# Time-mix of a two-block layer kernel: v centred in its transposition, and three pieces of work moved

### What is the reference?

```python
kk = heads(k * k_k)
kk = kk / jnp.maximum(jnp.sqrt(jnp.sum(kk * kk, axis=-1, keepdims=True)), 1e-12)
k = k * (1 + (a - 1) * k_a)
...
def step(state, inp):                       # state starts at 0
    r_t, w_t, k_t, v_t, kk_t, a_t = inp
    sa = jnp.einsum('bhvk,bhk->bhv', state, -kk_t)
    state = (state * w_t[:, :, None, :] + sa[..., None] * (kk_t * a_t)[:, :, None, :]
             + v_t[..., None] * k_t[:, :, None, :])
    y_t = jnp.einsum('bhvk,bhk->bhv', state, r_t)
...
mean = jnp.mean(y, axis=-1, keepdims=True)  # over the 64 channels of a head
var = jnp.mean(jnp.square(y - mean), axis=-1, keepdims=True)
y = ((y - mean) * lax.rsqrt(var + RW_GN_EPS)).reshape(B, S, RW_WIDTH)
y = y * lnx_w + lnx_b
bonus = (jnp.sum(r_h * k_h * r_k, axis=-1, keepdims=True) * v_h).reshape(B, S, RW_WIDTH)
return (y + bonus) * g
```

### What was edited?

- A constant `centre` (identity less 1/64 within a head) is added. v is turned by a matmul with it in place of the transpose. The head means of y, their subtraction and their two semaphores go; ScalarE squares y once its last part is added. TensorE no longer waits for that addition between the halves.
- In the r slots, `norm_sums` of k moves from behind the first slot to behind the first half of the second, and `norm_back` from behind the third slot to behind the fourth.
- In the mixing of r, the low part of the first half of slot n + 11 is taken between the subtraction and the four mixing steps; the second half stays behind them.
- In the inversion, the splits of slots n + 16, n + 17 and n + 18 on VectorE each stand one level later.

```diff
+    parts["centre"] = np.eye(P) - head / RW_N
...
-def shifted(c, dve, st, t, half, tiles, mu, mu_at, out, taken, split=None):
+def shifted(c, dve, st, t, half, tiles, mu, mu_at, out, taken, split=None, behind=None):
...
     st.did(dve.tensor_tensor(out[:, 0:tiles, :], z[:, 0:tiles, 0:256], z[:, 0:tiles, 1:257], ALU.subtract))
+    if behind:
+        lo_part(c, dve, behind, 0)
     for j in range(tiles):
...
         if b:
-            pe.wait_ge(S("yt_added"), 3)
             pe.wait_ge(S("gate_kept"), 6)
...
         for s in range(4):
-            products(c, pe, n + 5 + s, c.xa, t4(s), banks(c, 1, SEQ), BOTH, s == 0, s == 3)
-            if s == 0:
+            if s == 1:
+                products(c, pe, n + 6, c.xa, t4(1), banks(c, 1, SEQ), BOTH, False, False, halves=(0,), used=False)
                 pe.wait_ge(S("consts_rw_in"), 16)
                 pe.wait_ge(S("wa_taken"), b + 1)
                 pe.wait_ge(S("kk_squared"), b + 1)
                 norm_sums(c, pe, t, t["bon"], "kk_summed")
-            if s == 2:
+                products(c, pe, n + 6, c.xa, t4(1), banks(c, 1, SEQ), BOTH, False, False, halves=(1,))
+                continue
+            products(c, pe, n + 5 + s, c.xa, t4(s), banks(c, 1, SEQ), BOTH, s == 0, s == 3)
+            if s == 3:
                 norm_back(c, pe, t, t["bon"], 2 * b + 1)
...
-        for n_, (src, base) in enumerate(((t["bt"], 0), (t["kt"], 2), (t["v"], 4))):
+        for src, base in ((t["bt"], 0), (t["kt"], 2), (t["v"], 4)):
             for j in range(4):
                 for cc in range(2):
-                    m = pe.transpose(ps[:, base + j // 2, 128 * (2 * (j % 2) + cc):128 * (2 * (j % 2) + cc) + 128],
-                                     src[:, j, 128 * cc:128 * cc + 128], c.const("ident"))
+                    out = ps[:, base + j // 2, 128 * (2 * (j % 2) + cc):128 * (2 * (j % 2) + cc) + 128]
+                    part = src[:, j, 128 * cc:128 * cc + 128]
+                    if base == 4:
+                        m = pe.matmul(out, part, mask_of(t, "centre"), start=True, stop=True)
+                    else:
+                        m = pe.transpose(out, part, c.const("ident"))
             m.then_inc(S("turned_rw"), 1)
...
-        pe.wait_ge(S("yt_added"), 3 * (b + 1))
-        head_sums(t["yt"], 0, "means_done")
...
-        act.wait_ge(S("centred"), b + 1)
+        act.wait_ge(S("yt_added"), 3 * (b + 1))
         act.activation(t["sq"][:], t["yt"][:], ACT.Square).then_inc(S("centred_squared"), 1)
...
-        shifted(c, dve, st, t, 1, 4, "mu_rkv", 4 * b, t["r"], "rw_taken", n + 10)
-        split_lo(c, dve, n + 11)
+        shifted(c, dve, st, t, 1, 4, "mu_rkv", 4 * b, t["r"], "rw_taken", n + 10, n + 11)
+        lo_part(c, dve, n + 11, 1)
...
         kept_take(c, dve, t, 6 * b)
-        split_lo(c, dve, n + 16)
         for level in range(1, 6):
...
-            if level < 3:
-                lo_part(c, dve, n + 17, level - 1)
-            elif level < 5:
-                lo_part(c, dve, n + 18, level - 3)
+            if level == 1:
+                split_lo(c, dve, n + 16)
+            elif level < 4:
+                lo_part(c, dve, n + 17, level - 2)
+            else:
+                lo_part(c, dve, n + 18, level - 4)
...
-        dve.wait_ge(S("means_done"), b + 1)
-        dve.scalar_tensor_tensor(out=t["yt"][:], in0=half(0), scalar=-1.0 / RW_N, in1=t["yt"][:],
-                                 op0=ALU.mult, op1=ALU.add).then_inc(S("centred"), 1)
```

More of the change, by code:

```diff
@@ L74 @@
 CONSTS_RW = [("before", 64), ("upto", 64), ("after", 64), ("eye", 64), ("level0_t", 64)] + [
-    (f"level{n}", 64) for n in range(6)] + [("head_sel", 40)]
+    (f"level{n}", 64) for n in range(6)] + [("head_sel", 40), ("centre", 128)]
 def columns(table):
```

### Where does the old version spend its time?

One profiled execution on the slowest core, in us unless ns is written; L12 is line 12 of the kernel. 1 busy time (PEld: TensorE's weight loads), 2 busy tenths in 40 slices (PEclk: granted clock), 3 DMA queues, 4 the chain that ended last, 5 costly groups with the idle time before them and its releaser, 6 DMA issues.

```text
span 2543.9 us, 51922 instructions
## 1 busy us (share of the span) xinstructions
PE 2492.2 (98%) x22334; PEld 2423.1 (95%) x22334; DVE 1626.0 (64%) x1904; ACT 1180.9 (46%) x1631; POOL 135.8 (5%) x77
## 2 busy tenths in 40 slices
PE   7999999999999999999999999999999999999998
PEld 7999999999999999989998999999999999999987
DVE  6665667646545688478467555476666666666684
ACT  5444455544434563262345434455444444444463
POOL 0000000003500012032000000000000000000000
PEclk9999999999999999999999999999999999999999
DMA  6444444344555453242243555545555555555543
GB/s 230 149 161 153 148 148 159 128 161 166 180 184 183 166 209 134 85 164 103 84 170 112 183 218 183 189 163 183 192 187 182 189 190 181 186 192 183 200 180 132
DMA packets 59240, 425.59 MB, mean 167 GB/s; under 512 B 6592, under 2 KB 6720, under 8 KB 8544
## 3 DMA queue, kind: packets, MB, share of 16 engines
q1 hardware_dynamic: 58608, 421.71, 46.2%
q0 software_dynamic: 496, 1.82, 0.2%
HBM read 419.18 MB, written 4.33 MB: 166 GB/s over the span
## 4 chain that ended last, share of the span: by engine, by line
PE 88%; DVE 7%; ACT 2%; issue 1%; POOL 1%; DMA 0%; DVEq 0%; SPq 0%; POOLq 0%; ACTq 0%
PE banks L237 25%; PE banks L239 25%; PE banks L238 25%; DVE weights_lo_sb L200 2%; PE banks L291 1%; PE banks L2212 1%; PE banks L2211 1%; PE banks L2213 1%; PE banks L293 1%; PE banks L292 1%; PE banks L674 1%; PE banks L690 1%; PE banks L1328 1%; ACT weights_hi_sb L186 0%; POOL sums_sb L1084 0%
## 5 line engine op out<-in xcount | busy, mean ns | idle before, releaser
L237 PE MATMUL banks<-xa_hi_sb,weights_hi_sb 128*128 128x256 f32 (+1 forms) x4340 | 1237.1, 285 | 25.9 <-DVE xa_lo_sb L330 10.9
L239 PE MATMUL banks<-xa_hi_sb,weights_lo_sb 128*128 128x256 f32 (+1 forms) x4340 | 1225.0, 282 | 0.0
L238 PE MATMUL banks<-xa_lo_sb,weights_hi_sb 128*128 128x256 f32 (+1 forms) x4340 | 1223.0, 282 | 0.0
L200 DVE TENSOR_TENSOR weights_lo_sb<-raw_weights_sb,weights_hi_sb 128x1024 fp32r<-128x1024 f32 x786 | 939.3, 1240 | 270.5 <-ACT weights_hi_sb L186 264.6
L186 ACT CAST weights_hi_sb<-raw_weights_sb 128x1024 fp32r<-128x1024 f32 x786 | 778.6, 1047 | 569.2 <-DMA raw_weights_sb<-weights 568.9
L237 PEld LDWEIGHTS banks<-xa_hi_sb,weights_hi_sb 128*128 128x128 f32 x4340 | 816.7, 188 | 34.1 <-issue 20.8
L238 PEld LDWEIGHTS banks<-xa_lo_sb,weights_hi_sb 128*128 128x128 f32 x4340 | 819.4, 189 | 0.3
L239 PEld LDWEIGHTS banks<-xa_hi_sb,weights_lo_sb 128*128 128x128 f32 x4340 | 817.8, 188 | 0.0
L237 PE MATMUL banks<-xb_hi_sb,weights_hi_sb 128*128 128x256 f32 (+1 forms) x688 | 197.4, 287 | 2.9 <-DVE o_sb L933 2.0
L239 PE MATMUL banks<-xb_hi_sb,weights_lo_sb 128*128 128x256 f32 (+1 forms) x688 | 195.3, 284 | 0.0
L238 PE MATMUL banks<-xb_lo_sb,weights_hi_sb 128*128 128x256 f32 (+1 forms) x688 | 195.1, 284 | 0.0
(11 more groups left out here) (426 smaller groups left out, 2363.9 us busy)
## 6 DMA issues: line engine op xcount, KB each, us to landing
raw_weights_sb<-weights SPq DMA_DIRECT2D x393, 1024.0 KB, 4.8
h_sb<-h SPq DMA_DIRECT2D x4, 544.0 KB, 8.3
h_aside<-h_sb SPq DMA_DIRECT2D x1, 2176.0 KB, 11.3
h_sb<-h_aside SPq DMA_DIRECT2D x1, 2176.0 KB, 9.5
out<-y_sb SPq DMA_DIRECT2D x3, 512.0 KB, 2.7
conv_gate_sb<-ple_gain POOLq DMA_DIRECT2D x1, 512.0 KB, 4.4
conv_value_sb<-ple_gain POOLq DMA_DIRECT2D x1, 512.0 KB, 8.9
out<-y_sb SPq DMA_DIRECT2D x2, 256.0 KB, 3.1
```

Source lines behind the costliest of these rows:

```text
L200: dve.tensor_tensor(c.w_lo[n % RAW][:, half], c.raw[n % RAW][:, half], c.w_hi[n % RAW][:, half].bitcast(F32), ALU.subtract).then_inc(c.sem ...
L237: pe.matmul(out, w_hi[:, k, a], x_hi[:, tile, cols], start=begin, stop=False)
L238: pe.matmul(out, w_hi[:, k, a], x_lo[:, tile, cols], start=False, stop=False)
L239: done = pe.matmul(out, w_lo[:, k, a], x_hi[:, tile, cols], start=False, stop=end)
```

### How fast was the old version?

| | |
|---|---|
| time, median of 3 (lowest to highest) | 2545.41 us (2545.37 to 2545.63) |
| profiled execution: its time, its span | 2545.47 us, 2543.9 us |
| TensorE busy | 2492.2 us, 98% of the span |
| VectorE busy | 1626.0 us, 64% |
| ScalarE busy | 1180.9 us, 46% |
| GpSimd busy | 135.8 us, 5% |
| granted TensorE clock, mean | 0.998 |

### What was expected?

TensorE, busy for 98% of the span, was taken to set the end, with VectorE close behind in the k and r slots. 5.2 - 1.8 + 3.3 + 0.9 = 7.6 us less; expected 2538.2 us, range 2535.8 to 2541.2.

### What happened to the run time?

Change in run time: -0.28%.

The kernel after takes 2538.02 us (median of 9 runs, 2537.54 to 2538.82), the kernel before in the same session 2545.37 us. The ratio is 0.9972 (95% interval 0.9964 to 0.9981): 7.35 us less. The profiled executions differ by as much: spans of 2536.8 and 2543.9 us. TensorE stays busy for 98% of the span at a granted clock of 0.998.

A forecast was written before the change was run, and what follows sets the result against it.

The forecast's parts named there:

- new waits that it did not name: Place not given: some of the small gains should turn into other waits; no size given.
- k's norm and the split ahead of r's mixing: k and r slots: 1.4 us wait for squares and 1.0 us split wait per half go; together about 3.3 us less.
- the inversion: Level 1: the split of two halves leaves the path, up to 1.1 us of waits; counted as 0.9 us less.
- the means of y: End of each half: TensorE's wait for y's last addition and the head sums go, about 5.2 us in both halves.
- The doubled turn of v: Turn in each half: v's eight matmuls cost eight records more, about 0.9 us, or 1.8 us in both, given back.
- k's fourth slot: Ahead of this slot the k wait may partly return, its split reached no sooner, but hides behind the moved norm_back; no size.
- The other side: k and r slots paced by VectorE's splits, moved splits late for kept products, doubled v turn decides: about 2547 us.
- the loads of weights keep up: Weight loads keep up with the shorter queue, since they start as slots are used; no size given.

### Why was the prediction right in the time and wrong in one step?

The forecast was 2538.2 us and the kernel took 2538.0 us. That it came so close is partly luck: the terms added up to 7.6 us, and the forecast stood 0.4 us short of that for new waits that it did not name. The term for k's norm and the split ahead of r's mixing was 2.2 us too high, and that for the inversion 1.2 us too low.

**The main cause: the means of y left TensorE's queue.** The forecast priced the wait for the last addition to y and the head sums behind it at 5.2 us for the two halves (twice its 2.57 us is 5.1). Between the small matmuls behind the turn of v and the sums of squares, the time fell from 41.66 to 38.70 us in the first half and from 41.40 to 38.66 us in the second: 5.7 us. Of this the centring has 5.4 us: with the centring alone the two stretches took 38.94 and 38.67 us. The other 0.3 us, in the first half, is not the centring's. It is a wait of TensorE for an addition to y inside the scan, which was 0.72 us before and 0.71 us with the centring alone, but 0.34 us after and also with everything but the centring, where the stretch was 0.28 us shorter than before. With the centring alone the kernel took 2541.21 us, 4.3 us under the 2545.48 us of before; with everything else alone 2542.33 us. VectorE's freed operation has no part in it: with an unused operation of that size put back, 1.22 us long, the ratio to before stayed at 0.9972. (The wait for the head sums that stood ahead of that operation was not put back, so its share is not shown.)

**The doubled turn of v: right.** The forecast was 1.8 us given back, since in the trace an fp32 matmul has two records for each call and a transpose one. The turn grew from 2.62 to 3.54 us in each half, 1.84 us in both. With v turned by a plain transpose in the otherwise changed kernel, the stages were 1.82 us shorter. The Trainium skill, page "TensorE: Matmul & The Clock Gate", section "Terms", has TensorE's transpose mode as four times faster for fp32. Here it is twice: eight matmuls took 1.79 us and sixteen transposes 1.75 us, so the measurement decides and puts the doubled turn at 0.9 us in each half.

**k's norm and the split ahead of r's mixing: the step that failed.** For k's norm TensorE sums the squares of k over each head (`norm_sums`) and later spreads the inverse root over the channels (`norm_back`). The forecast gave the two changes 3.3 us: the 1.4 us wait for ScalarE's squares gone, r's stage on VectorE up to 1.73 us sooner, and with it the 1.0 us wait for a split in each half gone. They brought 0.5 us in the second half (50.29 to 49.76 us from r's first slot to the bonus sums) and 0.6 us in the first. Each sign was right: the 1.44 us wait went, VectorE began r's stage with no idle time in place of 1.73 us, and the 1.05 us wait went.

But the first was traded for 0.79 us ahead of the fourth slot of r's weights, whose split VectorE reaches no sooner: 18.7 us behind the start of r's first slot in both kernels. The forecast, which wrote of k's fourth slot, had that wait hidden behind the moved `norm_back`, and it was not, since `norm_back` now stands behind that slot and fills no time ahead of it.

The second was taken back. VectorE, begun sooner, stood 0.69 us for ScalarE's rounding of v's first slot, which comes behind ScalarE's exponentials, and then its two split halves took 6.02 us in place of 5.00 us, because they began earlier into GpSimd's two products with the exponentials (2.41 and 3.42 us). These had not moved: they wait for the exponentials, these for a product of VectorE ahead of r's stage (L1593), and GpSimd began 27.72 us behind the start of r's first slot in both kernels. The second half split ended 1.1 us behind GpSimd's end, in both kernels. So r's subtraction began at 1141.11 us, 2.95 us sooner than before, which is what the start of the stretch had been ahead already (2.94 us). With k's norm put back where it was, the time from r's first slot to v's third slot was 43.85 us against 43.84 us: its move was worth nothing there. With GpSimd's two products left out, the splits took 2.36 us, all three waits behind them vanished, the stretch took 47.74 us in place of 49.76 us, and the kernel 2535.07 us.

The Trainium skill, page "SBUF — State Buffer", section "SBUF: two separate sides", describes the port pair that VectorE and GpSimd share as an exclusive lock, held for a whole instruction, also against a VectorE operation with two inputs in SBUF; the trace agrees: in the kernel after each of the two half splits, 1.2 us when alone, ended 1.1 us after the end of one of GpSimd's products.

**The inversion: right, and under-priced.** The forecast counted 0.9 us for the split that left the path of the first level. In the second half the stretch fell from 57.85 to 55.91 us. Of these 1.94 us, 0.49 us is an unexplained gap that happened to be shorter (see the last section). The other 1.45 us lie at the two waits of 0.94 and 0.20 us in the first level; a stop costs more than the wait that is listed. The contention with GpSimd was at work here too, and the forecast did not see it: before, the two split halves took 4.54 us beside GpSimd's masking of 3.20 us, again ending 1.1 us behind it, and the additions that TensorE waited for stood behind them; moved one level later they took 2.36 us. The first half gave about 0.2 us (56.40 to 56.22 us); other kernels with the moved splits took 55.75 to 56.12 us there.

With that, the means 5.4, the turn -1.8, k's norm and r's split 1.1, the inversion 2.1 and the shorter wait in the scan 0.3 make 7.1 us, the difference of the spans. Of the inversion's share, 0.7 us are such gaps that were shorter in this execution (0.5 us in the second half, 0.2 us in the first), which is luck.

**The other side came in part.** The forecast's worst case had VectorE's splits set the pace in the k and r slots and the moved splits late for the kept products. The first did come: it is why the step above failed. The second did not: no wait for a split appeared in the inversion. That the loads of weights keep up held too: every wait of TensorE in the k, r and v slots behind r's start was ended by VectorE's splits or ScalarE's squares, none by a load.

### What carries over to other kernels?

When a reduction over channels is linear and follows a linear operator, fold it into a matrix that is applied anyway, and count its cost on the engine that sets the end: here it took 5.4 us off that queue and put 1.8 us on. Before counting a wait as won, follow each engine that feeds the stretch to its next wait: an engine that starts sooner may only meet the operation of its neighbour that did not move. Parts of a change that cancel in the sum are told apart by distances between the same two instructions of both traces, which agreed here to about 0.02 us in stretches that a part did not touch, while whole executions of one kernel spread by 1 to 3 us.

### What did the runs show of the hardware that was not expected?

- A stop of TensorE costs more than the idle time listed before it. The two stops of the inversion, listed at 1.14 us, gave 1.45 us. The three stops behind r's mixing, listed at 0.57, 0.21 and 0.41 us, cost 0.80, 0.47 and 0.76 us in the distance between the same matmuls of two traces. The listed idle time starts at the end of the last record, which is 0.28 us long, while matmuls in a row start 0.12 us apart.
- One gap that nothing in the profile explains stands in the third doubling level of every kernel's second half, and its length varied from run to run with nothing of the change: 1.12 us before, 0.63 us after, 0.81 us with the centring alone, 1.06 us with all but the centring, 0.96 us with the norm put back, 0.87 us with v turned plainly, 0.64 us with VectorE's operation kept, 0.82 us without GpSimd's products. With it taken out, the kernels with the moved splits have 55.28 to 55.30 us for the stretch and those without 56.70 to 56.73 us. The first half has one like it, of 0.54 to 0.96 us.
- VectorE's split halves, 1.2 us each alone, took 5.0 to 6.0 us for two beside GpSimd's products, 4.54 us beside its masking in the inversion, and 2.36 us with the products left out.
